# Block-diagonal gates of a recurrent mixer: two matmuls per gate and channel block, with a composed operand

## What was changed

Each block's gates now take two matmuls per gate: one with the block itself, one with a single operand for both neighbours. What is needed of the block below lies in its upper 64 partitions (64 to 127), what is needed of the block above in its lower 64. For the six blocks that need both, VectorE copies these halves into one of three bf16 buffers, each behind the cast of the block that it comes from; blocks with one neighbour use that neighbour as it is. The weights are laid out to match on the host. The four matmuls of a block's two gates are now four operations in the order own/r, own/i, other/r, other/i, and the latter two list the bank among what they read.

```diff
-        prs = [(gi, ii) for gi, (jj, ii) in enumerate(GPAIRS) if jj == j]
-        reads = [wgB] + [rstate[(i, ii)][3] for _, ii in prs]
-        rhs_l = [rstate[(i, ii)][2] for _, ii in prs]
...
-            def f(e, g=g, bk=bk):
-                for t, (gi, ii) in enumerate(prs):
-                    ins = e.matmul(bk[:, :], lhsT=wg[:, g, gi, :], rhs=rhs_l[t][:], start=(t == 0), stop=(t == len(prs) - 1))
-                return ins
-            S.op("pe", f, reads=reads, writes=[bkB], dur=len(prs) * MM, lat=0.25)
+        near = sorted(set(GPIECES[2 * j + 1][1]))
+        assert all(owner[rstate[(i, jj)][6]] == (i, jj) for jj in near + [j])
+        own, ownB = rstate[(i, j)][2:4]
+        if len(near) == 1:
+            other, otherB = rstate[(i, near[0])][2:4]
+        else:
+            other, otherB = cmb_of.pop((i, j))
+        bks = [nb(), nb()]
+        for half, (rhs, rhsB) in enumerate(((own, ownB), (other, otherB))):
+            for g, (bk, bkB) in enumerate(bks):
+                def f(e, g=g, bk=bk, half=half, rhs=rhs):
+                    return e.matmul(bk[:, :], lhsT=wg[:, g, 2 * j + half, :], rhs=rhs[:], start=(half == 0), stop=(half == 1))
+                S.op("pe", f, reads=[wgB, rhsB] + ([bkB] if half else []), writes=[bkB], dur=MM, lat=0.25)
...
         act(lambda e: e.activation(out=vb_[:], in_=v_, func=AF.Copy), [vB_], [vbB_])
+        for jj, rows in ((j + 1, slice(64, 128)), (j - 1, slice(0, 64))):
+            if 0 <= jj < NRC and len(set(GPIECES[2 * jj + 1][1])) == 2:
+                if (i, jj) not in cmb_of:
+                    cmb_of[(i, jj)] = (cmb[c_ctr[0] % 3], cmbB[c_ctr[0] % 3])
+                    c_ctr[0] += 1
+                cb, cbB = cmb_of[(i, jj)]
+                dve(lambda e, cb=cb, rows=rows: e.tensor_copy(out=cb[rows, :], in_=vb_[rows, :]), [vbB_], [cbB], 0.3)
...
-        for gi, (j, i) in enumerate(GPAIRS):
-            wg[:, g, gi, :] = full[128 * i:128 * i + 128, 128 * j:128 * j + 128]
+        for gi, (j, (up, low)) in enumerate(GPIECES):
+            wg[0:64, g, gi, :] = full[128 * up:128 * up + 64, 128 * j:128 * j + 128]
+            wg[64:128, g, gi, :] = full[128 * low + 64:128 * low + 128, 128 * j:128 * j + 128]
```

More of the change, by code:

```diff
@@ L249, with gate_pieces @@
 P_A0, P_R0, P_M0, NPIECE = 0, 8, 13, 21
-def gate_pairs():
-    pairs = []
+def gate_pieces():
+    pieces = []
     for j in range(NRC):
[L255 to L266, removed]
+        pieces.append((j, (j, j)))
+        lo, hi = HD * (128 * j // HD), HD * ((128 * j + 127) // HD) + HD
+        below = (j - 1) if lo < 128 * j else None
+        above = (j + 1) if hi > 128 * j + 128 else None
+        assert below is None or lo >= 128 * j - 64
+        assert above is None or hi <= 128 * j + 192
+        pieces.append((j, (above if above is not None else below, below if below is not None else above)))
+    return pieces
+GPIECES = gate_pieces()
+NGP = len(GPIECES)
 C_SCW, C_SCB, C_RGW, C_RGB, C_RBA, C_RBX, C_LAM, C_BM, C_GN, C_BADA = 0, 24, 32, 72, 82, 92, 102, 112, 128, 136
@@ L364, in build_nc @@
     ab, abB = sbs(NG, [128, TT], F32, "ab")
+    cmb, cmbB = sbs(3, [128, TT], BF16, "cmb")
     merged = sb([128, 8, TT], BF16, "merged"); mergedB = [S.buf(f"mg{j}") for j in range(8)]
@@ L598, in build_nc @@
     r_ctr = [0]
+    c_ctr = [0]
+    cmb_of = {}
     rstate = {}
```

## The computation

```python
def _rg_lru(v, w_a, b_a, w_x, b_x, lam):
    # v: (B, S, RG_W) conv output; block-diagonal gates over RG_HEADS blocks
    bn, s, w = v.shape
    vh = v.reshape(bn, s, RG_HEADS, RG_HEAD_DIM)
    r = jax.nn.sigmoid(jnp.einsum('bshd,hde->bshe', vh, w_a).reshape(bn, s, w) + b_a)
    i = jax.nn.sigmoid(jnp.einsum('bshd,hde->bshe', vh, w_x).reshape(bn, s, w) + b_x)
    log_a = -LRU_C * r.astype(jnp.float32) * jax.nn.softplus(-lam.astype(jnp.float32))
    a = jnp.exp(log_a)
    bterm = jnp.sqrt(-jnp.expm1(2.0 * log_a)) * (i * v).astype(jnp.float32)
    ...
```

## The kernel as it stood

| | |
|---|---|
| time, median of 3 runs | 1504.46 us (1504.42 to 1505.37) |
| profiled execution | 1506.31 us, span 1504.6 us on the slowest core |
| spans of the 8 cores | 1493.7 to 1504.6 us |
| mean granted TensorE clock | 0.989 to 0.993 of full speed |
| busy: TensorE, VectorE, ScalarE, GpSimd | 94%, 65%, 59%, 19% |
| TensorE idle from 380 to 1360 us | 980.0 - 975.2 us |

### Profiler output for the unedited kernel

The page is one execution under the profiler, slowest core; times in us unless marked ns, Lnnn a source line. Parts: engine busy times, 40 slices in busy tenths (PEclk is TensorE's granted clock), DMA queues, the critical chain, the costliest instruction groups (busy, mean ns, idle before and its releaser), DMA issues.

```text
span 1504.6 us, 22689 instructions; the slowest of 8 cores (1493.7 to 1504.6 us)
## 1 busy us (share of the span) xinstructions
PE 1418.4 (94%) x6715; PEld 654.4 (43%) x6848; DVE 981.4 (65%) x1435; ACT 887.1 (59%) x1321; POOL 282.5 (19%) x548
## 2 busy tenths in 40 slices
PE   1399999998999999999999999999999999999996
PEld 1144444434444444444444444444444444444443
DVE  2256887765686855777576865768557775768514
ACT  3335887863687347864488446873478645883221
POOL 2011122331132111220112101221112201121013
PEclk9899999999999999999999999999999999999999
DMA  9999868889789653446434553455534464345521
GB/s 176 219 223 208 214 123 173 137 208 247 204 190 300 197 175 116 170 157 211 152 120 168 205 183 121 142 199 194 174 116 172 161 209 157 119 141 182 182 85 71
DMA packets 47416, 259.65 MB, mean 173 GB/s; under 512 B 4800, under 2 KB 4928, under 8 KB 27584
## 3 DMA queue, kind: packets, MB, share of 16 engines
q1 hardware_dynamic: 36720, 216.64, 41.8%
q0 software_dynamic: 10576, 41.55, 17.9%
HBM read 260.40 MB, written 39.32 MB: 199 GB/s over the span
## 4 chain that ended last, share of the span: by engine, by line
PE 89%; DMA 7%; issue 1%; DVE 1%; ACT 1%; POOL 0%; POOLq 0%; DVEq 0%; SPq 0%; ACTq 0%
PE bank L555 60%; PE bank L724 9%; PE bank L716 7%; PE bank L654 6%; PE bank L759 6%; DMA ring_s<-wada 3%; DMA xb_s<-x 2%; DMA ring_s<-wm 1%; PE pst L536 1%; DMA out<-vbuf_s 0%; PE bank L791 0%; PE bank L916 0%; ACT hT_s L542 0%; DVE vbuf_s L765 0%; POOL ring_s L469 0%
## 5 line engine op out<-in xcount | busy, mean ns | idle before, releaser
L555 PE MATMUL bank<-hT_s,ring_s 128*128 128x512 bf16 x4009 | 899.2, 379 | 10.4 <-DVE vbuf_s L765 5.4
L555 PEld LDWEIGHTS bank<-hT_s,ring_s 128*128 128x128 bf16 x4096 | 400.4, 98 | 487.5 <-issue 8.2
L627 DVE SCALAR_TENSOR_TENSOR vbuf_s<-rbuf_s,cst_s,vbuf_s 128x512 f32<-128x512 f32 x240 | 178.8, 747 | 82.2 <-POOL rbuf_s L624 66.4
L724 PE MATMUL bank<-prg_s,ring_s 128*128 128x512 bf16 x632 | 148.0, 379 | 0.4
L735 POOL TENSOR_TENSOR merged_s<-ubuf_s,gbuf_s 128x512 bf16<-128x512 f32 x64 | 87.1, 1361 | 283.2 <-DVE gbuf_s L733 241.7
L574 ACT ACTIVATE pbuf_s<-bank 128x512 f32<-128x512 f32 x64 | 38.2, 596 | 167.5 <-PE bank L555 166.8
L759 PE MATMUL bank<-wout_s,merged_s 128*128 128x512 bf16 x471 | 108.2, 379 | 0.7
L687 DVE TENSOR_TENSOR_SCAN trb_s<-ab_s,hst_s,tib_s 128x512 f32<-128x512 f32 x80 | 106.2, 1336 | 0.0
L716 PE MATMUL bank<-pa_s,ring_s 128*128 128x512 bf16 x435 | 104.7, 379 | 0.7
L654 PE MATMUL bank<-vb_s,wg_s 128*128 128x512 bf16 x410 | 102.0, 379 | 0.3
L623 ACT ACTIVATE vbuf_s<-bank,cst_s 128x512 f32<-128x512 f32 x80 | 61.9, 775 | 67.5 <-PE bank L555 67.3
(11 more groups left out here) (118 smaller groups left out, 1626.4 us busy)
## 6 DMA issues: line engine op xcount, KB each, us to landing
ring_s<-wsc SPq DMA_DIRECT2D x85, 1024.0 KB, 5.1
ring_s<-wsc SPq DMA_DIRECT2D x48, 1088.0 KB, 5.0
xb_s<-x SPq DMA_DIRECT2D x64, 512.0 KB, 5.4
ring_s<-wm POOLq DMA_DIRECT2D x16, 1088.0 KB, 12.9
out<-vbuf_s SPq DMA_DIRECT2D x30, 512.0 KB, 5.4
wsc<-ring_s SPq DMA_DIRECT2D x8, 1088.0 KB, 5.2
ring_s<-wall POOLq DMA_DIRECT2D x8, 1024.0 KB, 45.5
wsc<-ring_s SPq DMA_DIRECT2D x8, 1024.0 KB, 12.8
```

Source lines behind the costliest of these rows:

```text
L555: ins = e.matmul(bk[:, :], lhsT=w[:, o:o + 128], rhs=hT[h][:, kc, :], start=(kc == 0), stop=(kc == 7))
L627: dve((lambda e, t=t, w=w: e.scalar_tensor_tensor(out=v_, in0=rb_[:, t:t + TT], scalar=w, in1=v_, op0=ALU.mult, op1=ALU.add)), [rbB_, vB_, ...
L724: ins = e.matmul(byb[:, :], lhsT=w[:, o:o + 128], rhs=prg[:, h, kc, :], start=(kc == 0), stop=(kc == NRC - 1))
```

## A guess before measuring

The prediction took TensorE, busy 94% of the span, to bound the kernel where the change acts. It summed 1504.5 - 20.7 - 1 + 12 = about 1495 us, put 1496, and gave the range 1484 to 1506 us.

## Timing with the edit

New time over old: 0.9932, so faster.

| | before | after |
|---|---|---|
| time, median of 5 runs | 1505.37 us | 1495.12 us |
| ratio of times, 95% interval | | 0.9932 (0.9917 to 0.9947) |
| profiled execution | 1506.31 us | 1498.57 us |
| its core spans | 1493.7 to 1504.6 us | 1480.3 to 1496.9 us |
| mean of the core spans (before: the executions beside the experiments) | 1500.0 us | 1487.4 us |

The changed kernel is faster by 10.25 us, 0.7%. Executions in which the cores of one die ran at a lower granted clock, one of the five after, are left out of the ratio and of every later comparison, and those cores out of the means of core spans.

The account below looks back on a forecast made before the run.

Parts of the forecast that it names:

- Removed matmuls: Gate matmuls on TensorE: 96 fewer at 0.216 us each, 20.7 us saved, nearly all on the path.
- The wait on TensorE's own signal: Third matmul of a block's gates waits for the first: hole of 0.12 to 0.17 us, 10 to 14 us over 80 gates.
- The way to slower: Signal takes 0.53 us, weight load 0.21 us behind it: hole 0.31 us, 25 us in all, 1508 us; chance of slower 0.12.
- The 96 copies on VectorE: Half-height copies added on VectorE, 65% busy: 0.37 us each, 36 us in all, expected to stay off the path.
- Relief of the loaded start: Gate weight table shrinks by 6/26, easing transfers in the loaded start: 1 us saved.

## Looking back

### Why the prediction was right

**The outcome.** The kernel became 10.25 us faster in the median of the slowest core, from 1505.37 to 1495.12 us, because 96 matmuls left a stream that TensorE runs without gaps; a wait that the change brought along gave back 40% of that. The two terms can be read apart. With the wait alone taken out of the changed kernel, the mean core span was 1478.5 us against 1500.0 before the change: 21.5 us, where 96 x 0.216 = 20.7 us of matmuls had gone. In the steady part, from the 1,500th to the 6,000th weight load outside the gates, the mean of eight cores was 1012.99 us before and 997.50 us without the wait; it holds the gates of six tiles, 72 removed matmuls, 72 x 0.2159 = 15.5 us, and the difference is 15.49. With the wait the same part took 1003.76 us, 6.26 us more, or 0.104 us for each of its 60 blocks.

**Removed matmuls, 20.7 us, nearly all on the path.** Right, as just shown. The reason holds too: the matmuls followed each other every 0.216 us on the engine that carries 89% of the chain, and around the gates of the steady tiles the kernel before lost nothing to waits (-0.001 us per block).

**The wait on TensorE's own signal, 10 to 14 us.** Right in mechanism, somewhat too large. The diff lists the bank among what the third and fourth matmul of a block read; the scheduler makes of that a wait until the first has signalled, though the kernel before added two or three matmuls into a bank 0.216 us apart with no wait between them. The hole ahead of the third matmul is 0.104 us per block in the mean; with ten blocks in each of eight tiles that is 80 x 0.104 = 8.3 us, against the 12 us in the sum. With this wait alone taken out it was 0.000 us. The prediction gave the signal 0.45 to 0.5 us, and it did take 0.50: in one block of the trace after, the first matmul starts at 795.37 us and the third weight load at 795.87. What was mis-sized is the step behind it: the prediction put a whole weight load of 0.1 us ahead of the third matmul, but the matmul starts 0.03 us after its load does, at 795.90 us, while the load's own record lasts 0.095 us. The Trainium skill, page "TensorE: Matmul & The Clock Gate", section "Architectural detail: the array is 16× 32×32, not 1× 128×128", says that a matmul can begin before its weight load is complete; these rows agree, with 0.03 against 0.095 us.

**The way to slower, a hole of 0.31 us per block and 1508 us.** It did not come. It asked for a weight load 0.21 us ahead of its matmul, as in the steady stream. Those 0.21 us are only how early a load is pulled forward while the previous matmul runs, not how long it must be ahead. A hole of 0.31 us does occur, but where nothing stands between the two matmuls: with the order own/r, other/r, own/i, other/i there are two of them per block, and the mean core span rose to 1530.3 us. In the order of the diff one more matmul, the second, stands in between and covers 0.216 us of the wait.

**The 96 copies on VectorE, 36 us, off the path.** Right that they cost nothing: with the copies alone taken out VectorE worked 34.9 us less, and both the mean core span (1487.4 us) and the hole per block (0.105 against 0.104 us) stayed. The estimate of 0.37 us per copy was rough: they took 0.29 us in the median and 0.51 in the mean, 48.9 us in all.

**Relief of the loaded start, 1 us.** The table of gate weights became smaller by 6/26, and the prediction counted 1 us for that in the first tiles, which wait for transfers. Not shown. The profiled executions reached the 1,500th weight load outside the gates after 380.6 us before and 379.0 us after, as means of eight cores whose single values lie up to 15 us apart, far more than such a term.

**The last 2 us.** That scatter also stands behind the last difference: the mean core span fell by 12.6 us, which is 20.7 - 8.3 = 12.4 almost exactly, and the median of the slowest core by 10.25. Which core is slowest is settled by the 1,500th load: from it to the end the eight cores took 1118.5 to 1118.8 us before and 1109.3 to 1110.8 us after. That it is the transfers of the start, and that the other 2 us are this scatter, is inferred and not shown by a run; but the kernel before, run again beside the experiments, had a median of 1507.26 us, 1.9 us above its first. So the closeness of the sum, 1495 us against 1495.12, is in part luck: a wait put 3.7 us too high made up for these 2 us, for the 1 us of relief that no run shows, and for the 0.9 us by which the kernel before was slower beside the change than in the sum (1505.37 against 1504.5 us).

### What to carry to other kernels

Where an engine runs without gaps on the chain, count its instructions and price the removed ones at their pitch (0.216 us here), not at the length of their records (0.379 us). Then look at what dependencies the new form declares: a result that an engine only adds to in order should not become a wait on its own signal; taking that one wait out of this kernel was worth another 8.9 us of mean core span. Where such a wait has to stay, put independent work between the two instructions, enough that their starts lie as far apart as the wait makes them, 0.53 us here: with none in between 0.31 us were lost each time, with one matmul 0.10, and with two it should be nothing, as 3 x 0.216 = 0.65 us (an estimate; no run had two). Look for such holes in the pauses of the weight loads, since overlapping matmul records hide them.

### What the runs showed of the hardware that was not expected

The copies come in two lengths. In the changed kernel's trace 73 of the 96 take about 0.29 us and 23 are longer, up to 1.70 us; 20 of these 23 overlap GpSimd's sum of the two merged branches (L746). Overlap alone does not make a copy long: 14 of the 73 short ones overlap the sum too. In 13 of those the copy started first, by 0.13 to 0.24 us, while in 19 of the 20 long ones the sum did. All 96 in one row, and one of the long ones in the timeline:

```profile
L641 DVE COPY cmb_s<-vb_s x96: 274/291/1702, 109.8 to 1329.0; 64x512 bf16<-64x512 bf16 x96
```

```profile
299.04 1.28 POOL L746 TENSOR_TENSOR merged_s<-ubuf_s,gbuf_s 128x512 bf16<-128x512 f32 x1
299.05 1.42 DVE L641 COPY cmb_s<-vb_s 64x512 bf16<-64x512 bf16 x1
```

The copy begins 0.01 us behind the sum and ends 0.15 us behind it. The sum pays in other places: its mean is 1361 ns in the kernel before, 1391 ns with the copies taken away and 1565 ns with them. Where the gates' order was changed so that nothing stands between a matmul and the one that waits for it, the copies fall at other times: 4 of the 96 are long, and the sum's mean is 1318 ns. The Trainium skill, page "SBUF — State Buffer", section "Who interferes with whom", says that a VectorE copy in a mode that uses both port pairs holds or waits for the pair shared with GpSimd for a whole instruction. The long copies agree with that, 1.42 us in place of 0.29 in the rows above; that these copies use both port pairs no run shows. In this kernel it costs nothing, since neither engine is on the path; on a busier VectorE a copy of 0.29 us would have to be priced at its mean, 0.51 us.
